# Eight product-tile buffers, and two loads moved behind the last prompt tile, in a hybrid decoder layer

## The diff under test

There are eight `ust` tiles in place of four, tiles 4 to 7 in a part of `v`, which is written by gate(10) first; ScalarE waits there for all writes of `ust`. The loads of `wv1` and of `st_cs` now wait until the last prompt block (`x(3)`) has landed, and stand behind `rms(2)`. Every engine's program is also written as a list of calls in place of the loop over `ORDER`; the order of each engine's compute stays the same, and some waits and semaphore increments move into the functions.

```diff
+    ust += [sb("ust%d" % i, [128, 512], BF16, [v0 + 5 * NT * 2 + 1024 * (i - 4)]) for i in range(4, 8)]
...
-    ud_out, u4_in, cs_in, up_out = ring("ud_out", 4), ...
+    ud_out, u4_in, cs_in, up_out = ring("ud_out", 8), ...
...
 # ScalarE
             def gate(m):
                 c, k = divmod(m, 5)
+                if m == 10:
+                    for t in ud_out:
+                        e.wait_ge(*t.total())
...
 # VectorE, glu(n)
                 e.wait_ge(*act_done["sgl", n])
-                if n >= 4:
-                    e.wait_ge(*ud_out[n % 4]["ud", n - 4])
+                if n >= 8:
+                    e.wait_ge(*ud_out[n % 8]["ud", n - 8])
...
-                e.tensor_tensor(out=ust[n % 4][0:np_, :], ...
+                e.tensor_tensor(out=ust[n % 8][0:np_, :], ...
...
 # GpSimd
+            def second_v(j):
+                e.wait_ge(*pe_done["ada", 7])
+                for i in range(4, 8):
+                    e.wait_ge(*x_in[i][3])
+                e.dma_start(out=wv1[:, 4096 * j:4096 * j + 4096], in_=w_vg[1, :, 4096 * j:4096 * j + 4096]).then_inc(*vg_in.up(j))
+
+            def old_u(h):
+                for i in range(4, 8):
+                    e.wait_ge(*x_in[i][3])
+                e.dma_start(out=ud[h, :, :, 64:82, :].rearrange("c t b g -> (c t) (b g)"),
+                            in_=st_cs[h].rearrange("c t b g -> (c t) (b g)")).then_inc(*cs_in.up(h))
...
             rms(0, 128)
             rms(1, 128)
-            e.wait_ge(*pe_done["ada", 7])
-            for j in range(2):
-                e.dma_start(out=wv1[:, 4096 * j:4096 * j + 4096], in_=w_vg[1, :, 4096 * j:4096 * j + 4096]).then_inc(*vg_in.up(j))
             rms(2, 128)
-            for h in range(2):
-                e.dma_start(out=ud[h, :, :, 64:82, :].rearrange("c t b g -> (c t) (b g)"),
-                            in_=st_cs[h].rearrange("c t b g -> (c t) (b g)")).then_inc(*cs_in.up(h))
+            second_v(0)
+            second_v(1)
+            old_u(0)
+            old_u(1)
             rms(3, 128)
...
 # SyncE
             def write_u(n):
                 h, i = tile(n)
                 e.wait_ge(*dve_done["u", n])
-                t = ust[n % 4].rearrange("p (c g) -> p c g", c=4)
+                t = ust[n % 8].rearrange("p (c g) -> p c g", c=4)
...
                 if h:
                     e.wait_ge(*pool_done["ul", 15])
+                elif part == 2:
+                    e.wait_ge(*cs_in.total())
+                for n in ((range(4, 12), range(12, 16), (16,)), (range(22, 30), range(30, 34), (17,)))[h][part]:
+                    e.wait_ge(*ud_out[n % 8]["ud", n])
```

More of the change, by code:

```diff
@@ L449, in turn, with pro @@
                 ins.then_inc(*pe_done.up("turn", part))
-            def pro(k):
+            def pro(k, q):
                 if k < NB:
+                    r = 4 * k + q
+                    if r == 0:
+                        e.wait_ge(*kb_in.total())
                     e.wait_ge(*dve_done["xn", k, 3])
[L454 to L462, removed]
+                    if r >= 3:
+                        e.wait_ge(*(dve_done if r - 3 in HT_DVE else act_done)["hT", r - 3])
+                    for kc in (2 * q, 2 * q + 1):
+                        for i in range(4):
+                            ins = e.transpose(psb(4 + r % 3)[:, (kc % 2) * 512 + i * 128:(kc % 2) * 512 + i * 128 + 128],
+                                              xn[k % 2][:, i, kc * 128:(kc + 1) * 128], identb)
+                    ins.then_inc(*pe_done.up("xt", k, q))
                 else:
@@ L584, in ln @@
                 ins.then_inc(*pe_done.up("ln", n))
-            for i in range(8):
+            for i in range(0, 8):
                 ada(i)
-                if i == 3:
-                    e.wait_ge(*kb_in.total())
             turn(0)
[L591 to L598, removed]
-            dt_proj()
-            e.wait_ge(*ka_in["ka"])
@@ L601, in _ @@
[L601 to L619, removed]
+            for i in range(0, 4):
+                pro(0, i)
@@ new lines, in _ @@
+            vg(0)
+            vg(1)
+            for i in range(0, 4):
+                pro(1, i)
+            for i in range(2, 6):
+                vg(i)
+            for i in range(0, 4):
+                pro(2, i)
+            for i in range(6, 10):
+                vg(i)
+            for i in range(0, 4):
+                pro(3, i)
+            for i in range(10, 14):
+                vg(i)
+            pro(4, 0)
+            for i in range(14, 17):
+                vg(i)
+            dt_proj()
@@ new lines, in _ @@
+            vg(17)
+            vg(18)
+            cums()
+            vg(19)
+            toep(0)
+            toep(1)
+            ct(0)
+            vg(20)
+            toep(2)
+            toep(3)
+            ct(1)
+            vg(21)
+            toep(4)
+            toep(5)
+            vg(22)
+            toep(6)
+            toep(7)
+            vg(23)
+            toep(8)
+            toep(9)
+            vg(24)
+            toep(10)
+            toep(11)
+            vg(25)
+            toep(12)
@@ new lines, in _ @@
+            toep(13)
+            vg(26)
+            toep(14)
+            toep(15)
+            for i in range(27, 34):
+                vg(i)
+            for i in range(0, 6):
+                gate(i)
+            toep(16)
+            toep(17)
+            gate(6)
+            toep(18)
+            toep(19)
+            gate(7)
+            toep(20)
+            toep(21)
+            gate(8)
+            toep(22)
+            toep(23)
+            gate(9)
+            toep(24)
+            gate(10)
@@ new lines, in _ @@
+            toep(25)
+            toep(26)
+            gate(11)
+            toep(27)
+            toep(28)
+            gate(12)
+            toep(29)
+            toep(30)
+            gate(13)
+            toep(31)
+            for i in range(14, 25):
+                gate(i)
+            stat()
+            for i in range(25, 30):
+                gate(i)
+            ln(0)
+            gate(30)
+            ln(1)
+            gate(31)
+            ln(2)
+            gate(32)
+            ln(3)
@@ new lines, in _ @@
+            gate(33)
+            ln(4)
+            gate(34)
+            ln(5)
+            gate(35)
+            ln(6)
+            gate(36)
+            ln(7)
+            gate(37)
+            ln(8)
+            gate(38)
+            ln(9)
+            gate(39)
+            for i in range(10, 20):
+                ln(i)
+            ada_late(0)
+            ln(20)
+            ada_late(1)
+            ln(21)
+            ada_late(2)
+            ada_late(3)
+            ln(22)
+            ada_late(4)
@@ new lines, in _ @@
+            ln(23)
+            ada_late(5)
+            ln(24)
+            ada_late(6)
+            ada_late(7)
+            ln(25)
+            ada_late(8)
+            ln(26)
+            ada_late(9)
+            ln(27)
+            ada_late(10)
+            ada_late(11)
+            ln(28)
+            ada_late(12)
+            ln(29)
+            ada_late(13)
+            ln(30)
+            ada_late(14)
+            ada_late(15)
+            ln(31)
+            ln(32)
+            turn(1)
@@ L928, in _, with hidden @@
             e.wait_ge(*pool_done["ones"])
-            def pro(k):
-                if k == NB:
-                    return
+            def hidden(r):
+                k, q = divmod(r, 4)
                 e.wait_ge(*dve_done["G_all"])
[L934 to L942, removed]
+                e.wait_ge(*pe_done["xt", k, q])
+                for kc in (2 * q, 2 * q + 1):
+                    ins = e.activation(out=hT[:, kc, blk(k)], in_=psb(4 + r % 3)[:, (kc % 2) * 512:(kc % 2) * 512 + 512], func=AF.Identity,
+                                       bias=modT[:, kc, 0:1], scale=G_all[:, kc, 0:1])
+                ins.then_inc(*act_done.up("hT", r))
             def glu(n):
@@ L985, in row, with step_dt, decays @@
                 e.activation(out=dst, in_=ps[r % 4][0:17, :], func=AF.Copy).then_inc(*act_done.up("mr", r))
[L987 to L1013, removed]
+            def step_dt(k):
+                if k == 0:
+                    e.wait_ge(*dve_done["dtabs"])
+                    e.activation(out=ncum, in_=ncum, func=AF.Exp)
+                    e.activation(out=dtn_s, in_=dtn_s, func=AF.Exp).then_inc(*act_done.up("dtx"))
+                else:
+                    e.wait_ge(*act_done["dtx"])
+                    e.activation(out=dtv, in_=ncum, func=AF.Ln, bias=1.0)
+                    e.activation(out=dt_s, in_=dtn_s, func=AF.Ln, bias=1.0).then_inc(*act_done.up("dtl"))
+            def decays(k):
+                if k == 0:
                     e.wait_ge(*pe_done["cq"])
@@ L1032, in _, with stat @@
+            def stat(k):
+                if k == 0:
                     e.wait_ge(*dve_done["var"])
                     e.activation(out=mst[:, 1, :], in_=mst[:, 2, :], func=AF.Ln, bias=epsb).then_inc(*act_done.up("lnv"))
+                else:
```

(464 more changed lines are left out.)

250 lines of the change are left out of this document (101 added, 149 removed).

## The computation

```python
shift, scale, gate = jnp.split(jax.nn.silu(c) @ w_ada + b_ada, 3, axis=-1)
h = rmsnorm(x, g_pre) * (1.0 + scale[:, None]) + shift[:, None]
proj = h @ w_in
conv_val, conv_glu, conv_gate, z, xbc, dt_raw, m_conv, m_ssm = split_cols(proj, IN_SIZES)
u = conv_val * jax.nn.sigmoid(conv_glu)                       # the product tiles
u, new_conf_buf = causal_dwconv(u, conf_buf, conf_dw_w, conf_dw_b)   # width 31
u = jax.nn.silu(layernorm(u, conf_ln_g, conf_ln_b)) * jax.nn.silu(conv_gate)
branch_conv = u @ w_conf_out
# then the SSD branch (short convolution, scan in chunks of 128), gated merge, w_o, residual
```

## Where the time went without the edit

| | us |
|---|---|
| median of three runs | 1430.85 |
| the three runs | 1413.76, 1430.85, 1563.65 |
| the profiled execution, own time | 1416.81 |
| its span (slowest core, core 1) | 1415.3 |
| spans of the eight cores | 1402.3 to 1415.3 |

### Profiler output for the unedited kernel

The page is one execution under the profiler, slowest core; times in us unless marked ns, Lnnn a source line. Parts: engine busy times, 40 slices in busy tenths (PEclk is TensorE's granted clock), DMA queues, the critical chain, the costliest instruction groups (busy, mean ns, idle before and its releaser), DMA issues.

```text
span 1415.3 us, 29179 instructions; the slowest of 8 cores (1402.3 to 1415.3 us)
## 1 busy us (share of the span) xinstructions
PE 1295.0 (92%) x8604; PEld 676.8 (48%) x8604; DVE 773.1 (55%) x1519; ACT 746.7 (53%) x1468; POOL 567.3 (40%) x613
## 2 busy tenths in 40 slices
PE   5659888786889999999999999999989999999997
PEld 2334454443545555555555555555544444444443
DVE  1433577868215767768786877778683122111133
ACT  1223552647547877777877887778863111111143
POOL 1100340600035656666666656666640002232255
PEclk9979999997789999999999999999999999999999
DMA  9985545532320463534444453534336424152056
GB/s 285 238 158 106 102 77 118 99 60 46 119 47 7 93 136 78 128 87 108 95 112 107 101 136 81 138 75 115 71 100 193 141 48 105 23 104 39 7 199 233
DMA packets 125520, 152.65 MB, mean 108 GB/s; under 512 B 29374, under 2 KB 105406, under 8 KB 121242
## 3 DMA queue, kind: packets, MB, share of 16 engines
q1 hardware_dynamic: 112410, 104.70, 24.6%
q0 software_dynamic: 12960, 46.08, 20.3%
HBM read 155.76 MB, written 43.95 MB: 141 GB/s over the span
## 4 chain that ended last, share of the span: by engine, by line
PE 72%; DMA 11%; DVE 7%; issue 4%; SPq 3%; ACT 2%; POOL 1%; DVEq 0%; ACTq 0%; POOLq 0%
PE ps L638 19%; PE ps L781 12%; PE ps L784 7%; PE ps L634 6%; PE ps L489 6%; PE ps L918 4%; DMA wa<-w_ada 2%; DMA ud<-ust 2%; PE ps L557 2%; PE ps L670 2%; DMA RH<-cumd 2%; PE ps L438 1%; DVE bst L1336 1%; DMA rb<-w_c 1%; PE ps L578 1%
## 5 line engine op out<-in xcount | busy, mean ns | idle before, releaser
L638 PE MATMUL ps<-hT,rb 128*128 128x512 bf16 x1536 | 361.9, 381 | 0.0
L638 PEld LDWEIGHTS ps<-hT,rb 128*128 128x128 bf16 x1536 | 147.2, 98 | 164.4 <-issue 3.4
L1140 ACT ACTIVATE sgc<-ps 128x512 f32<-128x512 f32 (+1 forms) x80 | 40.8, 522 | 236.3 <-PE ps L784 231.0
L489 PE MATMUL ps<-wv,hT 128*128 128x512 bf16 (+1 forms) x544 | 126.5, 393 | 19.9 <-DVE ust L1307 16.8
L634 PE MATMUL ps<-xpad,Dg 128*128 128x512 bf16 x512 | 133.1, 383 | 7.1 <-POOL xpad L1823 6.7
L1831 POOL TENSOR_TENSOR Hd<-HT,dt_all 128x256 f32<-128x256 f32 x128 | 84.2, 658 | 108.5 <-DVE HT L1485 102.7
L781 PE MATMUL ps<-yn,rc 128*128 128x512 bf16 x512 | 115.7, 379 | 0.0
L1056 ACT ACTIVATE xact<-ps,KF 128x512 bf16<-128x512 f32 x128 | 87.5, 684 | 46.5 <-PE ps L634 44.8
L1599 DVE TENSOR_TENSOR sgc<-ps,sgc 128x512 f32<-128x512 f32 (+1 forms) x40 | 23.2, 596 | 147.0 <-ACT sgc L1140 147.0
L1051 ACT ACTIVATE xpad<-ps 128x512 bf16<-128x512 f32 x128 | 76.3, 596 | 42.2 <-PE ps L638 25.9
L1470 DVE SCALAR_TENSOR_TENSOR MT<-ps,cbm 128x512 bf16<-128x512 f32 x128 | 87.4, 683 | 16.7 <-ACT ps L1066 16.1
(11 more groups left out here) (267 smaller groups left out, 2542.6 us busy)
## 6 DMA issues: line engine op xcount, KB each, us to landing
h0f<-st_h SPq DMA_DIRECT2D x64, 256.0 KB, 3.9
o_hs<-h0f SPq DMA_DIRECT2D x64, 256.0 KB, 2.9
wa<-w_ada SPq DMA_DIRECT2D x12, 1024.0 KB, 16.4
rb<-w_wg POOLq DMA_DIRECT2D x8, 1536.0 KB, 12.6
xt<-xp SPq DMA_DIRECT2D x16, 512.0 KB, 15.5
h0T<-st_hT POOLq DMA_DIRECT2D x32, 256.0 KB, 4.2
ynd<-ynst SPq DMA_DIRECT2D x32, 256.0 KB, 3.1
yn<-ynd SPq DMA_DIRECT2D x4, 2048.0 KB, 20.8
```

The lines of the kernel that those rows point to most:

```text
L489: ins = e.matmul(ps[2 * (n % 2) + j][0:np_, :], lhsT=hT[:, kc, a:a + np_], rhs=w[:, j, kc, :], start=(kc == 0), stop=(kc == 7))
L638: ins = e.matmul(bank, lhsT=w[:, kc, c0_:c0_ + 128], rhs=hT[:, kc, blk(s)], start=(kc == 0), stop=(kc == 7))
```

## Timing with the edit

The edit saved 1.3% of the run time.

The changed kernel takes 1400.24 us (median of six runs, 1398.82 to 1403.07), against 1423.78 us for six runs of the kernel before. The ratio is 0.9873 with a 95% interval of 0.983 to 0.9916: faster by 1.3%. The forecast was 1403 us. Best against best the kernels differ by 14.9 us (1398.82 against 1413.76 us, 1.1%), and the mean span of the cores by 14.4 us (1.0%); whether the rest of the 1.3% is the change's is not shown.

The account below looks back on a forecast made before the run. TensorE was taken to set the pace in the first 150 us; 13.66 us of wait plus 1.78 us of low clock, 15.4 us, less about 2 us, brings 1416.8 us to about 1403 us; range 1388 to 1424 us.

Parts of the forecast that it names:

- The wait to be removed: TensorE's wait from about 89 us for `glu(4)`, held up by the write of tile 0: 13.66 us, gone with eight buffers.
- The matmuls behind the wait: The 64 matmuls after TensorE's gap take 15.75 us at the lower clock against 13.97 us: 1.78 us to gain.
- small waits behind `square(3)` and `glu(8)`: Waits expected to remain after the change, `glu(8)` at about 101 us: about 2 us taken off the gain.
- The last prompt block: Its 2.1 MB, needed early by `square(3)`, take about 11 us at 183 GB/s and land near 81 us.
- The second weights: Their moved loads start near 82 us and are needed at about 135 us, so they are off the path.
- everything later moves with the chain: All work after the removed wait should move with it: from 1416.8 us to about 1403 us, 1%.
- The strongest counter-case: Moved loads collide with writes of tiles 1 to 7; wait returns at `glu(8)` to `glu(12)`, second weights late: 1422 us.

## Review

### Why the prediction was right, and which of its terms were mis-sized

The forecast was 1403 us with a range of 1388 to 1424 us, and the kernel took 1400.24 us, a ratio of 0.9873 to the kernel before. The main cause is that TensorE no longer waits for a product tile near 90 to 103 us: 10.3 to 13.7 us on the eight cores before, none after. Two waits stood one behind the other: `glu(4)`, VectorE's making of product tile 4, waited for the write of tile 0, whose buffer it takes, and behind it `square(3)`, VectorE's first pass over the last prompt block, would have waited for that block's x tiles. It takes both parts of the change. With eight buffers and the loads where they were, TensorE's wait was 4.3 to 5.9 us and the mean span of the core pairs at an undisturbed clock (a mean above 0.958) fell by 6.7 us; with the loads moved and four buffers the undisturbed cores still waited 3.9 to 9.3 us and it fell by 5.6 us; with both it fell by 14.0 us, on another chip, beside the kernel before on that chip. With neither, only the rewriting into lists of calls, it fell by about 1 us.

From the start of the transposes of the third prompt block to that of the fourth the eight cores took 31.1 us in the mean before and 16.7 us after: 14.4 us less, of which 12.2 us is the wait and the rest, about 2.2 us, is in the main what the matmuls behind it lost to the lower clock (1.8 us on the slowest core).

The forecast was 13.4 us off 1416.8 us; the profiled execution went from 1416.81 to 1403.07 us, 13.7 us, and the mean span fell by 14.4 us. That the number came so near is in part luck: the wait was sized on the slowest core, 1.5 us above the mean, and 2 us were taken off for waits that did not come. The two misses point opposite ways.

Point by point:

- The wait to be removed was read as 13.66 us in the slowest core. That is right for that core; the mean of the eight was 12.2 us.
- The matmuls behind the wait were said to lose 1.78 us to the lower clock, 15.75 us against 13.97 us for 64. After the change the 64 matmuls behind the same transposes took 13.97 us. This term held.
- About 2 us were taken off for small waits behind `square(3)` and `glu(8)`. This term was mis-sized: neither waits for a transfer in the changed kernel. `glu(8)` ran at 102.83 us straight behind its sigmoid. The forecast had bounded the write's landing by 102.10 us, its time with the loads in its way, and they no longer were.
- The last prompt block was said to land near 81 us, by 183 GB/s for its 2.1 MB. It landed near 77 us: 6.9 us after the last issue at 70.3 us. The rate was the wrong row to take, as 183 GB/s was the mixed traffic of prompt tiles, casting loads (float32 read, bfloat16 written) and 32 KB writes. Of 182 GB/s between 70 and 75 us in the kernel before, the prompt tiles had 54; without the casting loads they moved at 320 GB/s. The miss cost nothing, since `glu(4)` comes at 86 us.
- The second weights were said to be off the path. They started at 79.3 us and landed within 17.5 us, by about 97 us, and their first matmul came after 136 us.
- The forecast said that everything later moves with the chain. The mean start of the sample block's transposes moved from 133.4 to 118.3 us, 15.1 us, of which 0.7 us was already there at the third block's transposes, ahead of the wait. The mean span moved from 1408.2 to 1393.8 us, 14.4 us. Nearly all of the gain reached the end.
- The strongest counter-case, that the moved loads collide with the small writes and the wait returns at `glu(8)` to `glu(12)`, had a true premise. On the slowest core the writes issued from 79.9 to 89.1 us, beside the moved loads, took 11.7 to 24.8 us to land. With eight buffers that is hidden: tile 2's write has landed by 106.1 us and `glu(10)`, which needs its buffer, runs at 112.6 us. With four buffers it is the wait that the loads alone leave at `glu(6)` or `glu(7)`.

What the trace before could have shown more plainly is how nearly the two waits coincided. The passes `square(3)` behind `glu(4)` show no idle time before them there, since the x tiles were in by the time the write was; their landing, 32.5 us after the issue at 68.8 us, tells that this second wait was only hidden. By the rule in the Trainium skill's "DMA: Bandwidth & Descriptors", section "Queues, rings and completion order", a DMA engine works off the entries of one queue in their order and takes turns between queues; by that rule the write of tile 0 starts only behind the x tiles ahead of it. The trace agrees: the write was issued from 69.95 us on, its first piece moved at 96.5 us, the last x tile landed at 101.3 us, and `glu(4)` had the buffer at 102.1 us.

### What to carry to other kernels

When a wait is about to be removed, look up the landing times of every transfer that the instructions right behind it need: one that lands just before the old wait ends is the next wait, and shows no idle time yet. More buffers absorb slow writes, and a load that isn't needed for 50 us can stand behind one that is needed next, but either one alone gave less than half here (6.7 and 5.6 us of 14.0). Where run times scatter more than the effect, a named wait in the trace, read core by core, settles it.

### What the runs showed of the hardware

The spread of landing times under two queues was wide. Four loads of 512 KB each, issued over 2 us, landed 14.0 to 32.5 us after issue beside two casting loads from the other queue (1 MB each as written), and 5.0 to 6.9 us without them (on the slowest core; over the eight cores 11.9 to 32.5 us and 5.0 to 9.0 us). While they were in flight the stretch from 70 to 75 us moved 182 GB/s in the kernel before at a DMA share of 1.04, and 320 GB/s at 0.81 in the changed one (columns: length of the stretch, busy time of PE, PEld, DVE, ACT, POOL, then clock, DMA share, GB/s), before and after:

```profile
70.00:75.00 5.00, 5.00 (x36) 3.42 (x35) 5.00 (x10) 2.89 (x4) 0.00 (x0) 0.76 1.04 182
```

```profile
70.00:75.00 5.00, 4.45 (x35) 3.70 (x36) 5.00 (x11) 2.89 (x4) 0.00 (x0) 0.50 0.81 320
```

The trace's records of single pieces between 70 and 75 us tell what filled the share. In the kernel before, the pieces of the casting loads, 8,192 bytes as written in bfloat16 and 16,384 as read in float32, took 904 ns each and 86% of the engines' time; those of the prompt tiles, 4,096 bytes, took 207 ns each and 17%. In the changed kernel only prompt-tile pieces moved, 164 ns each. The GB/s column counts a casting load by the bytes that it writes, half of those that it reads (the page lists one of 128 by 4096 elements as 1024.0 KB); by the bytes read the first stretch moved some 303 GB/s (an estimate from these pieces), and the two kinds of piece took nearly the same there, 0.055 and 0.051 ns a byte. So the low rate is mostly the way of counting, and the prompt tiles were slow because they had a sixth of the engines. None of the 256-byte pieces of the product tiles moved in either stretch.

The issuing engine is held as well. Most of the 128 issues of product writes took 0.43 us on SyncE, the longest 8.1 us before and 13.7 us after (duration min, median and max in ns), before and after:

```profile
L2020 SPq DMA_DIRECT2D ud<-ust x128: 302/430/8110, 69.9 to 241.9; - x128
```

```profile
L2423 SPq DMA_DIRECT2D ud<-ust x128: 302/430/13656, 70.9 to 230.1; - x128
```

Both stood where the other queue's loads were in flight (from 73.4 and from 89.1 us). In the kernel before, the write of tile 2, whose product was ready at 77.6 us, was issued only at 93.4 us for this reason, so a late write began with a late issue too.
